# Differential attention scores in an encoder layer: 64-row products of both components, in quarters of 512 keys

**Trace summary.** How to read it: one execution, slowest core, us unless ns; L and a number is a source line. 1 busy time by engine, 2 the same in 40 slices (tenths; PEclk the granted TensorE clock), 3 DMA queues, 4 the chain that set the end, 5 groups by cost and what they waited for, 6 DMA issues and landing times.

```text
span 575.0 us, 6773 instructions; the slowest of 8 cores (563.4 to 575.0 us)
## 1 busy us (share of the span) xinstructions
PE 532.3 (93%) x2662; PEld 443.7 (77%) x2662; DVE 321.4 (56%) x417; ACT 249.8 (43%) x354; POOL 146.4 (25%) x112
## 2 busy tenths in 40 slices
PE   6999999999999977699894998899999999999995
PEld 5887788888888877688683876778888888888884
DVE  3948417607704735778874696553664646369321
ACT  5756215305305413244585564555544443357211
POOL 1523203401500301565785594030000000000000
PEclk9999999999999989799897899999999999999999
DMA  7934805525433899959759539607865345566211
GB/s 220 284 112 130 288 26 146 172 121 144 133 164 95 256 251 298 238 186 277 242 136 289 166 97 304 258 0 210 283 228 196 146 169 227 191 227 205 82 36 36
DMA packets 41718, 104.46 MB, mean 182 GB/s; under 512 B 3892, under 2 KB 20276, under 8 KB 36020
## 3 DMA queue, kind: packets, MB, share of 16 engines
q1 hardware_dynamic: 41688, 104.04, 57.5%
HBM read 84.07 MB, written 17.86 MB: 177 GB/s over the span
## 4 chain that ended last, share of the span: by engine, by line
PE 70%; DMA 12%; DVE 6%; issue 6%; SPq 3%; ACT 1%; POOL 1%; POOLq 0%; DVEq 0%; ACTq 0%
PE banks L1442 21%; PE banks L1171 14%; PE banks L1163 12%; PE banks L1467 8%; PE banks L1290 4%; PE banks L1276 4%; DMA k_stacked<-k_stacked 3%; DMA q_stacked_lo<-q_nat_lo 3%; PE banks L1315 2%; DMA wk_raw<-in_w_k 2%; DMA gate_up_raw<-in_w_gate_up 2%; DMA w_own_raw<-in_w_own 2%; PE banks L1301 1%; DVE w_out_lo L1006 1%; PE banks L1340 1%
## 5 line engine op out<-in xcount | busy, mean ns | idle before, releaser
L1442 PE MATMUL banks<-gate_up_hi,z_t_hi 128*128 128x512 f32 x176 | 70.6, 401 | 0.7 <-DVE z_t_lo L1080 0.7
L1442 PE MATMUL banks<-gate_up_hi,z_t_lo 128*128 128x512 f32 x176 | 69.0, 392 | 0.0
L1442 PE MATMUL banks<-gate_up_lo,z_t_hi 128*128 128x512 f32 x176 | 68.8, 391 | 0.0
L1060 DVE TENSOR_TENSOR gate_up_lo<-gate_up_raw,gate_up_hi 128x2048 fp32r<-128x2048 f32 x21 | 48.1, 2292 | 34.5 <-ACT gate_up_hi L722 34.5
L803 DVE SCALAR_TENSOR_TENSOR x_lo<-x_raw,gain,x_hi 128x512 fp32r<-128x512 f32 x32 | 46.0, 1467 | 24.7 <-ACT sq L545 15.4
L1163 PE MATMUL banks<-x_hi,wk_hi 128*128 128x512 f32 x124 | 49.1, 396 | 2.6 <-DVE wk_lo L816 2.6
L1163 PE MATMUL banks<-x_lo,wk_hi 128*128 128x512 f32 x128 | 50.3, 393 | 0.8 <-DVE wk_lo L816 0.8
L1171 PE MATMUL banks<-wv_hi,x_hi 128*128 128x512 f32 x128 | 50.8, 397 | 0.0
L1163 PE MATMUL banks<-x_hi,wk_lo 128*128 128x512 f32 x128 | 50.2, 392 | 0.0
L1171 PE MATMUL banks<-wv_hi,x_lo 128*128 128x512 f32 x128 | 50.2, 392 | 0.0
L1171 PE MATMUL banks<-wv_lo,x_hi 128*128 128x512 f32 x128 | 50.2, 392 | 0.0
(11 more groups left out here) (164 smaller groups left out, 1222.9 us busy)
## 6 DMA issues: line engine op xcount, KB each, us to landing
gate_up_raw<-in_w_gate_up SPq DMA_DIRECT2D x22, 1024.0 KB, 7.3
w_down_raw<-in_w_down SPq DMA_DIRECT2D x22, 512.0 KB, 4.5
w_own_raw<-in_w_own SPq DMA_DIRECT2D x16, 512.0 KB, 10.7
k_stacked<-k_stacked SPq DMA_DIRECT2D x4, 2048.0 KB, 14.4
x_raw<-in_x_blocks SPq DMA_DIRECT2D x12, 512.0 KB, 8.2
window<-bias_vectors SPq DMA_DIRECT2D x4, 1088.0 KB, 15.8
k_stacked<-k_hi SPq DMA_DIRECT2D x8, 512.0 KB, 5.7
k_stacked<-k_lo SPq DMA_DIRECT2D x8, 512.0 KB, 7.0
```

Of the source, the lines that this page charges most:

```text
L1060: nc.vector.tensor_tensor(gu[c % 3][1][:, four], gu_raw[c % 3][:, four], gu[c % 3][0][:, four].bitcast(FP32), ALU.subtract).then_inc(gu_lo ...
L1442: last = nc.tensor.matmul(banks[:, idx % 4], z_t[z][:, kt, t * P:(t + 1) * P], gu[c % 3][w][:, kt], start=(kt == 0 and i == 0), stop=(kt = ...
```

**Old kernel.**

| | before |
|---|---|
| median of the runs | 581.43 us |
| the profiled execution | 576.76 us |
| its span, slowest core | 575.0 us |
| spans of the 8 cores | 563.4 to 575.0 us |
| granted TensorE clock | 0.972 to 0.985 |
| busy share: PE, DVE, ACT, POOL | 93%, 56%, 43%, 25% |
| DMA share, 220 to 240 us | 0.99 and 1.03 |
| PE busy, 310 to 320 us | 3.87 of 10 us, granted clock 0.51 |

**Computes.**

```python
s = jnp.einsum('bqhcd,bkhcd->bhcqk', q_blk, k, ...) + bias[None, :, None]   # c = 0, 1; d = 64
p = jax.nn.softmax(s, axis=-1)
a = p[:, :, 0] - lam * p[:, :, 1]
return jnp.einsum('bhqk,bkhe->bqhe', a.astype(v.dtype), v)
```

**Patch.** Keys and queries keep their own layout, component 0 on rows 0 to 63 and component 1 on rows 64 to 127. Each pass is one product of 64 rows for each component, and the two components alternate, each with a bank of its own. A step is a quarter: 512 keys of both components, 6 products of 64 rows; quarters alternate between two pairs of banks. VectorE's operation is 512 wide, 8 for a unit, and the exponentials of both components wait for the last quarter. The eight DMAs that copied the queries are gone. The semaphore targets follow.

```diff
-SCORE_PIECES = {9: ((0, 0), (0, 1)), 10: ((0, 2),), 11: ((0, 3),), 12: ((1, 0), (1, 1)), 13: ((1, 2),), 14: ((1, 3),)}
+SCORE_QUARTERS = {9: ((0, 0), (0, 1)), 10: ((0, 2),), 11: ((0, 3),), 12: ((1, 0), (1, 1)), 13: ((1, 2),), 14: ((1, 3),)}
...
-    k_dram = nc.dram_tensor("k_stacked", (HEADS, 2, P, SEQ), FP32, kind="Internal").ap()
+    k_dram = nc.dram_tensor("k_split", (HEADS, 2, P, SEQ), FP32, kind="Internal").ap()
...
-        half_min = keep("half_min", [P, 2])
+        run_min = keep("run_min", [P, 2, 3])
...
-        q_nat = [at(STATS + 4 * K * n, f"q_nat_{'hi' if n == 0 else 'lo'}", [P, HEADS, OWN], F32R) for n in range(2)]
-
-
-        k_st = [at(16 * K * i, f"k_stacked_{i}", [P, 2, SEQ], F32R) for i in range(2)]
+        q_nat = [at(48 * K + 4 * K * n, f"q_nat_{'hi' if n == 0 else 'lo'}", [P, HEADS, OWN], F32R) for n in range(2)]
+
+
+        k_st = [at(16 * K * i, f"k_head_{i}", [P, 2, SEQ], F32R) for i in range(2)]
         v_head = [at(32 * K + 8 * K * n, f"v_head_{'hi' if n == 0 else 'lo'}", [P, KEY_TILES, P], F32R) for n in range(2)]
-        q_st = [at(48 * K + 8 * K * n, f"q_stacked_{'hi' if n == 0 else 'lo'}", [P, 2, HEADS, OWN], F32R) for n in range(2)]
...
-        scores = [banks[:, 2 * i:2 * i + 2].rearrange("p b n -> p (b n)") for i in range(2)]
+        scores = [[banks[:, 2 * i + c] for c in range(2)] for i in range(2)]
...
-                    for c in range(2):
-                        sp.dma_start(k_dram[:, c, DH * n:DH * n + DH, cols].rearrange("h p s -> p h s"),
-                                     k_part[n][DH * c:DH * c + DH].bitcast(FP32)).then_inc(k_stored, 16)
+                    sp.dma_start(k_dram[:, n, :, cols].rearrange("h p s -> p h s"), k_part[n][:, :, :].bitcast(FP32)).then_inc(k_stored, 16)
...
-                    sp.wait_ge(bias_added, 8 * (h - 1))
+                    sp.wait_ge(bias_added, 16 * (h - 1))
...
-                sp.dma_start(k_st[h % 2][:, :, :].bitcast(FP32), k_dram[h].rearrange("c p s -> p c s")).then_inc(k_loaded[h % 2], 16)
+                sp.dma_start(k_st[h % 2][:, :, :].bitcast(FP32), k_dram[h].rearrange("n p s -> p n s")).then_inc(k_loaded[h % 2], 16)
...
-            for n, ready in enumerate((q_hi_ready, q_lo_ready)):
-
-                sp.wait_ge(ready, HEADS)
-                for c in range(2):
-                    for up in range(2):
-                        sp.dma_start(q_st[n][DH * up:DH * up + DH, c].bitcast(FP32),
-                                     q_nat[n][DH * c:DH * c + DH].bitcast(FP32)).then_inc(q_loaded, 16)
             for n in range(OWN_SLOTS + 4, OWN_TILES):
                 load_own(n)
-            sp.wait_ge(q_loaded, 16 * 8)
+            sp.wait_ge(own_stat_ready, 1)
...
-                act.wait_ge(bias_added, 4 * u + 2 * c + 2)
+                act.wait_ge(bias_added, 8 * u + c + 7)
...
-                    act.wait_ge(own_added, SQ_ADDS)
...
-            def add_bias(u, piece):
+            def add_bias(u, j, c):
+
                 h, t = divmod(u, TILES)
-                c, half = divmod(piece, 2)
+                n = 8 * u + 2 * j + c
                 place = exp_0[u % 3][:, :] if c == 0 else exp_1[u % 2][:, :]
-                dve.wait_ge(scores_ready, 4 * u + piece + 1)
-                if t == 0 and piece == 0:
+                dve.wait_ge(scores_ready, 4 * u + j + 1)
+                if t == 0 and j == 0 and c == 0:
                     dve.wait_ge(window_loaded[h % 2], 16 * (h // 2 + 1))
-                if u == 0 and piece == 0:
-                    dve.wait_ge(k_stored, 64 * BLOCKS)
+                if n == 0:
+                    dve.wait_ge(k_stored, 32 * BLOCKS)
                     dve.wait_ge(v_stored, 32 * BLOCKS)
-                if piece == 0 and u >= 3:
+                if j == 0 and c == 0 and u >= 3:
                     dve.wait_ge(group_turned, GROUPS * (u - 2))
-                if piece == 2 and u >= 2:
+                if j == 0 and c == 1 and u >= 2:
                     dve.wait_ge(mixed_ready, 2 * u - 2)
-                if half:
-                    dve.wait_ge(bias_added, 4 * u + piece)
-                elif u:
-                    dve.wait_ge(bias_added, 4 * u - 2 + 2 * c)
-                start = half * HALF + t * P
-                nc.vector.tensor_tensor_reduce(out=place[:, half * HALF:(half + 1) * HALF], in0=scores[piece % 2],
-                                               in1=window[h % 2][:, start:start + HALF], op0=ALU.add, op1=ALU.min, scale=-1.0,
-                                               scalar=half_min[:, c:c + 1] if half else HIGHEST,
-                                               accum_out=(neg_max[:, u, c:c + 1] if half else half_min[:, c:c + 1])).then_inc(bias_added, 1)
+                if n >= 2:
+                    dve.wait_ge(bias_added, n - 1)
+                start = j * BANK + t * P
+                nc.vector.tensor_tensor_reduce(out=place[:, j * BANK:(j + 1) * BANK], in0=scores[j % 2][c],
+                                               in1=window[h % 2][:, start:start + BANK], op0=ALU.add, op1=ALU.min, scale=-1.0,
+                                               scalar=run_min[:, c, j - 1:j] if j else HIGHEST,
+                                               accum_out=(run_min[:, c, j:j + 1] if j < 3 else neg_max[:, u, c:c + 1])).then_inc(bias_added, 1)
...
-                if n in SCORE_PIECES:
-                    for u, piece in SCORE_PIECES[n]:
-                        add_bias(u, piece)
+                if n in SCORE_QUARTERS:
+                    for u, j in SCORE_QUARTERS[n]:
+                        add_bias(u, j, 0)
+                        add_bias(u, j, 1)
...
-                    if u + 2 < UNITS:
-                        add_bias(u + 2, g)
+                    if u + 2 < UNITS and g:
+                        for j in range(g - (g == 1), g + 1):
+                            add_bias(u + 2, j, 0)
+                            add_bias(u + 2, j, 1)
...
-            def score_piece(u, piece):
+            def score_quarter(u, j):
+
                 h, t = divmod(u, TILES)
-                c, half = divmod(piece, 2)
-                if 4 * u + piece >= 2:
-                    pe.wait_ge(bias_added, 4 * u + piece - 1)
-                if t == 0 and piece == 0:
+                n = 4 * u + j
+                if n >= 2:
+                    pe.wait_ge(bias_added, 2 * (n - 1))
+                if t == 0 and j == 0:
                     pe.wait_ge(k_loaded[h % 2], 16 * (h // 2 + 1))
-                for b in range(2):
-                    for n in range(2):
-                        last = nc.tensor.matmul(scores[piece % 2][:, b * BANK:(b + 1) * BANK], q_st[n][:, c, h, t * P:(t + 1) * P],
-                                                k_st[h % 2][:, c, half * HALF + b * BANK:half * HALF + (b + 1) * BANK],
-                                                start=(n == 0), stop=(n == 1))
+                for i, (q, k) in enumerate(PASSES):
+                    for c in range(2):
+                        rows_ = slice(DH * c, DH * c + DH)
+                        last = nc.tensor.matmul(scores[j % 2][c], q_nat[q][rows_, h, t * P:(t + 1) * P],
+                                                k_st[h % 2][rows_, k, j * BANK:(j + 1) * BANK], start=(i == 0), stop=(i == 2))
...
-                    pe.wait_ge(q_loaded, 16 * 8)
+                    pe.wait_ge(q_lo_ready, HEADS)
...
-                if n in SCORE_PIECES:
-                    for u, piece in SCORE_PIECES[n]:
-                        score_piece(u, piece)
+                if n in SCORE_QUARTERS:
+                    for u, j in SCORE_QUARTERS[n]:
+                        score_quarter(u, j)
...
-                    score_piece(u + 2, 0)
+                    score_quarter(u + 2, 0)
```

More of the change, by code:

```diff
@@ L244, in build @@
             sem, ("own_added", "own_stat_ready", "own_mean_ready", "own_col_ready", "own_spread", "own_rstd_ready"))
-        own_done, q_scaled_ready, q_hi_ready, q_lo_ready, q_loaded = map(
-            sem, ("own_done", "q_scaled_ready", "q_hi_ready", "q_lo_ready", "q_loaded"))
+        own_done, q_scaled_ready, q_hi_ready, q_lo_ready = map(
+            sem, ("own_done", "q_scaled_ready", "q_hi_ready", "q_lo_ready"))
         conv_read, conv_step, conv_m_ready, conv_hi_ready, conv_lo_ready = map(
@@ L367, in _ @@
             load_own(3)
-            sp.wait_ge(k_stored, 16 * 4 * BLOCKS)
+            sp.wait_ge(k_stored, 32 * BLOCKS)
             load_k(0)
@@ L418, in load_gate_up @@
                     sp.dma_start(gu_raw[c % 3][:, four], w_gate_up[c, :, four]).then_inc(gu_loaded[c % 3][i], 16)
-            sp.wait_ge(bias_added, 4 * UNITS)
+            sp.wait_ge(bias_added, 8 * UNITS)
             sp.dma_start(rows[:, :, :], x_own).then_inc(rows_loaded, 16)
@@ L596, in split_k @@
                 if b:
-                    act.wait_ge(k_stored, 64 * b)
+                    act.wait_ge(k_stored, 32 * b)
                 for h in range(HEADS):
@@ L1393, in _ @@
                 if ahead:
```

(8 more changed lines are left out.)

**Estimate beforehand.** TensorE was taken to set the attention loop's pace, except at the waits for the copied queries and the last head's keys. The terms -4.2 - 5.5 + 2 + 2 = -5.7 us gave 575.7 us, range 566 to 587 us.

**Effect.** Change in run time: +1.5%.

The changed kernel takes 587.65 us in the median (lowest 585.06), the kernel before 581.66 us in runs on the same chips. The ratio is 1.0149, 95% interval 1.0098 to 1.0201: slower by about 8.7 us, a difference clear of noise though under 2%. In some executions of either kernel the cores of one half of the chip, or of both, show a lower clock and take longer; the ratios leave these out, so they do not follow from the medians. The profiled execution took 589.9 us; its span is 588.1 us on the slowest core, and the eight spans lie between 576.9 and 588.1 us.

The account below looks back on a forecast made before the run.

Parts of the forecast that it names:

- The wait for the copied queries: Attention loop's start: first scores wait 4.2 us for copied queries; without the copies this goes, -4.2 us, all on the path.
- The cheaper score products: Attention loop, TensorE: 128 products (29.4 us) become 192 costing like 96 (22.1 us), -7.3 us, of which -5.5 us stay.
- The disputed mechanism: Score products on TensorE: two halves of the rows run at once; shown by no trace row, taken as likely.
- More work for VectorE: Attention loop: 64 operations of 512 instead of 32 of 1024, 44.0 us against 39.9, +4.1 us, half on path, +2.
- The late exponential: ScalarE's first exponential of a unit waits about 1.4 us for the last quarter; idle time takes most, +2 us counted.
- The wait for the last head's keys takes up what falls on it: Scores of head 3: a quarter of the products' gain, that of units 4 and 5, only lengthens this 8.0 us wait.
- The way to the other side: Score products: halves do not overlap, 192 products cost 44.2 us (+14.7, about 3.7 into the key wait), kernel about 590 us.

**Why the prediction was wrong.**

The forecast was 575.7 us, faster by 5.7 us; measured was 587.65 us, slower by 1.5% (0.98% to 2.01%), just above the range of 566 to 587 us. The main cause is a ring of waits in the attention loop that the change closes by letting both exponentials of a unit wait for its last quarter. That wait alone, put into the old kernel with nothing else of the change, cost 1.9% (1.4% to 2.4%), as much as the whole change within the noise. In the traces all of the loss lies between the first and the last turned group: 80.0 us before and 93.7 us after in the mean of the eight cores, and 89.1 us with the late wait alone. Point by point:

- **The wait for the copied queries, -4.2 us, all on the path.** The wait did go and the first products started 4.3 us earlier, but on the slowest cores nothing followed: VectorE was still in the convolution of the tiles before, and began its first bias operation at 244.12 us, before at 244.08 us. The step that failed is "all on the path": a second finish stood right behind the first. VectorE's convolution even ended later, at 243.8 us and not 241.5 us, since five of its small operations took about 2.5 us in place of 0.4 to 0.5 us, each while GpSimd was splitting a weight tile (before, four did). GpSimd did three splits in the second such stretch (7.59 us), before two (4.75 us); that the missing copies brought their weights earlier is a reading of the traces and was not tested. In the mean of the eight cores the convolution ended 2.8 us later (244.9 us, before 242.1) and the first turned group started only 1.2 us earlier. Besides, the first exponential of unit 0, which needed only the first component's scores, ran at 246.97 us before and, now waiting for all quarters, at 254.06 us.
- **The cheaper score products, -7.3 us, -5.5 us of it on the path.** The disputed mechanism, two row halves at once, is real: with all products put on one half they started 0.23 us apart, as 128-row ones do, and on two halves they start in pairs 0.23 us apart. The size was wrong, since nothing was put down for the edges of a group of six. Alone in the loop six products took 0.90 us, where 0.69 us was reckoned, and the old four took 1.01 us there, reckoned at 0.92; over all steps the gain is about 4 us (an estimate from these distances) and not 7.3. How much of it reached the time was not measured apart. The Trainium skill, "TensorEngine Tiling (Array Packing)", section Key Properties, says that changing the tiling mode drains TensorE; the trace agrees in so far as the product that follows the last pair starts after 0.33 us in place of 0.23 us.
- **More work for VectorE, +4.1 us, +2 us on the path.** The busy time was well sized: 64 operations were busy 44.4 us, before 39.9 us, +4.5 us. The half that was put on the path was a guess, and what the busy time alone cost was not measured; what counted was how many of them stood in the ring. With as many operations, but those of one quarter moved ahead of the reciprocal and so out of the ring, a step of the loop took 9.9 us in place of 11.1 us.
- **The late exponential, +2 us.** This is the step that failed and turned the sign, in its size and in what it was set against. It was sized at 1.4 us a unit, two VectorE operations. But the first component's minimum used to be ready behind the second turned group and now comes behind the fourth. In the kernel before, these two moments lie 289.66 - 285.38 = 4.3 us apart (ends of the two lines), and 5.0 and 3.6 us apart in the two units that follow; the first component's exponential of that unit started at 287.25 us, 2.4 us before the later one:

```profile
285.29 0.09 DVE L936 DVE_READ_ACCUMULATOR2_ANT neg_max<- 128x1 f32 x1
...
289.58 0.08 DVE L936 DVE_READ_ACCUMULATOR2_ANT neg_max<- 128x1 f32 x1
```

Then the wait was set against ScalarE's idle time, 2.5 us a unit, as if each engine's slack were its own. But ScalarE takes its instructions in the order in which they are written, and the exponential that waits stands in front of the next unit's turned groups and of the second exponential; VectorE's reciprocal waits for that one, and the bias operations behind the reciprocal make the minimum that the next exponential waits for. One round of this ring in the changed kernel is 11.1 us: 5.1 us on ScalarE (exponential, two turned groups, exponential) and 6.1 us on VectorE (reciprocal, seven bias operations, two splits). A unit went from 9.6 to 11.8 us on the slowest core, ScalarE's wait for the minimum in the loop from nothing to 10.7 us, and the last exponential from 337.33 to 348.21 us. In place of +2 us, the late wait alone made the stretch of the turned groups 9.1 us longer. In the old kernel the ring takes another way, in the unit whose chain was followed: through TensorE's value and score products too. That bunched bias operations lengthen the ring of the changed kernel is shown as well: spread over the four groups, with the late exponentials kept, the kernel came out 0.6% above the old one on the same chip (0.3% to 0.9%), and the stretch at 87.4 us.
- **The wait for the last head's keys takes up what falls on it.** Right: it shrank from 8.0 to 5.7 us as the loop ahead of it grew, so about 2 us of the loss were given back there.
- **The way to the other side** was put as halves that do not overlap, at about 590 us. The time came near it by another cause, so that nearness is chance; with the overlap taken away (both components' products on one half of the rows) the changed kernel took 594.74 us in one timing.

What stays open: how the 1.5% divides exactly between the late wait and the bunching. In the stretch of the turned groups the late wait alone makes 9.1 of 13.7 us, and undoing the bunching takes back 6.3; both lengthen one chain and do not add up. Open too is whether moving the reciprocal behind the bias operations pays: the stretch was 4.7 us shorter in one execution, but the time (1.4% above the old kernel, 0.6% to 2.3%) doesn't say.

**What to carry to other kernels.**

Before you charge a new wait against an engine's idle time, follow it once round: who waits behind the waiting instruction on the same engine, and does one of them feed what it waits for? If so the loop can't go round faster than the sum of the ring's links, and once that sum is above the old period, the idle time of no engine pays for it. Measure the distance between two rounds, not the total of a wait: with the last quarter's scores issued earlier, ScalarE's wait in the loop fell from 10.7 to 1.4 us, and the loop was no faster. When two components are made to finish together so that their products can share the array, ask what used to start as soon as the first one was done.

**What the runs showed of the hardware.**

- Going from 128-row to 64-row products and back costs about 0.11 us and 0.10 us: the first two pairs take 0.57 us instead of 0.45 us, and the last pair is followed by other products after 0.33 us instead of 0.23 us. In front of 128-row products the entry costs something too where turned groups stand before them (0.32 us to the second product in place of 0.23 us), and nothing behind projection tiles. A lone group of six so takes 0.90 us against the old four's 1.01 or 0.93 us, where 0.69 us would be the three pairs alone; two groups back to back take 1.58 us.
- Two 64-row products on different halves of the rows start together, and the next two 0.23 us later; on the same half each starts 0.23 us after the one before, as a 128-row product does.
- The order of the products did not matter. With three on one half listed ahead of three on the other, the records still start in pairs, and the kernel took 587.27 us against 587.65 us (1.8% and 1.5% above the old one, with overlapping intervals). The Trainium skill, "TensorE: Matmul & The Clock Gate", section The mechanism, says that matmuls start strictly in program order; the records of this run differ from that, though which stage re-ordered them is not shown.
- A VectorE operation on 128x256 elements took 2.5 us beside a GpSimd operation and 0.4 to 0.5 us without one. The Trainium skill, "SBUF — State Buffer", section Summary: rules for kernel authors, says that a VectorE operation with two SBUF inputs and a GpSimd one reading SBUF block each other on a shared port; the trace agrees, with 5.10 us for two VectorE operations while GpSimd's two splits ran (227.71 us on, 4.86 us).
